# Scan inputs in row groups, other PSUM banks, a gate half in quarters, and x0 and x1 loaded whole

## The edit

- `scan_inputs`: the operand is `b_c`, without the zeros (256 KB in one load, no clearing of b_big). Each matmul reads 32 rows, four in turn on the four row groups, each writing its own bank (4 to 7). A pair of chunks is now one stage on these four banks, VectorE waits for the pair, and chunks 2 and 3 are both computed after the first `outputs`.
- Banks are given by a table, `BANKS`, instead of the two rings; xc, cc and others get other banks, and the four y outputs share one bank.
- All 8 `powers` and all 8 `earlier` stand together after the fifth gc unit, instead of in groups of four between gc units. `outputs` 1 and 2 come two weight units sooner in the order.
- The second half of the gate is computed in two parts of 256 columns, and sigmoid, product and square follow in those parts.
- x0 and x1 are loaded whole (rows of 4 KB) instead of in halves (rows of 2 KB). They are still split in halves.
- The first guess of the inverse root takes one instruction less.

```diff
-    U_SIDE = [("u", 4), ("u", 5), ("u", 6)]
-    MAIN = [j for j in dict.fromkeys(job_of(u) for u in UNITS if u[0] != "wu") if j not in U_SIDE]
-    SIDE = U_SIDE + [("own_norm", 0), ("u_t", 0)]
-    SIDE += [("e_t", b) for b in range(G // 4)] + [("v", b) for b in range(G // 4)]
-    SIDE += [("bu_r", 0), ("bu_i", 0), ("bu_r", 1), ("bu_i", 1), ("y", 0), ("bu_r", 2), ("bu_i", 2), ("y", 1),
-             ("bu_r", 3), ("bu_i", 3), ("y", 2), ("y", 3), ("x1_t", 0), ("x1_t", 1)]
-    main_index = {j: n for n, j in enumerate(MAIN)}
-    side_index = {j: n for n, j in enumerate(SIDE)}
-    side_count = {j: n + 1 for n, j in enumerate(j for j in SIDE if j not in U_SIDE)}
+    BANKS = [(("u", b), (b,)) for b in range(7)] + [(("own_norm", 0), (7,)), (("u", 7), (0,)), (("gc", 0), (1,))]
+    BANKS += [(("u_t", 0), (4,))] + [((name, b), ((5, 6, 7, 4)[b % 4],)) for name in ("e_t", "v") for b in range(G // 4)]
+    BANKS += [(("gc", 1), (2,)), (("gs", 0), (3,)), (("bu", 0), (4, 5, 6, 7)), (("rc", 0), (0,)), (("rc", 1), (1,))]
+    BANKS += [(("rs", 0), (2,)), (("y", 0), (3,)), (("bu", 1), (4, 5, 6, 7)), (("rs", 1), (0,)), (("bc", 0), (1,))]
+    BANKS += [(("bc", 1), (2,)), (("xc", 0), (0,)), (("cc", 0), (4,)), (("xc", 1), (5,)), (("cc", 1), (6,))]
+    BANKS += [(("xc", 2), (7,)), (("cc", 2), (0,)), (("xc", 3), (1,)), (("cc", 3), (2,)), (("glu", 0), (3,))]
+    BANKS += [(("co", 0), (4,)), (("so", 0), (5,)), (("co", 1), (6,)), (("so", 1), (7,)), (("wo", 0), (0,)), (("wo", 1), (1,))]
+    BANKS += [(("ple", 0), (2,)), (("ple", 1), (3,)), (("x1_t", 0), (4,)), (("x1_t", 1), (5,)), (("gate", 0), (6,))]
+    BANKS += [(("gate", 1), (7,)), (("gate", 2), (0,))]
+    bank_of = dict(BANKS)
+    before_on_bank, last_on_bank = {}, {}
+    for job, used in BANKS:
+        before_on_bank[job] = list(dict.fromkeys(last_on_bank[b] for b in used if b in last_on_bank))
+        last_on_bank.update((b, job) for b in used)
+
+    PARTS = [slice(0, HALF), slice(HALF, HALF + HALF // 2), slice(HALF + HALF // 2, D)]
+    SIDE = [("own_norm", 0), ("u_t", 0)] + [(name, b) for name in ("e_t", "v") for b in range(G // 4)]
+    SIDE += [("in", 0), ("in", 1), ("out", 0), ("in", 2), ("in", 3), ("out", 1), ("out", 2), ("out", 3), ("x1_t", 0), ("x1_t", 1)]
+    side_count = {j: n + 1 for n, j in enumerate(SIDE)}
 ...
-        b_big = at("b_big", 160, [P, 2, PAIRS, P])
+        b_c = at("b_c", 160, [P, 2, KS, P])
 ...
+        def ps(job):
+            return banks[:, bank_of[job][0], :]
+
+        def rotated_inputs(c, ri):
+            first = (2 * (c % 2) + ri) * NT
+            return banks[:, 4:8, first:first + NT]
+
+        def y_cols(c):
+            return slice(c * NT, (c + 1) * NT)
+
+        def gate_ps(part):
+            return ps(("gate", part))[:, 0:PARTS[part].stop - PARTS[part].start]
 ...
-        def wait_piece(engine, piece):
-            u, j = piece
-            if u in HALVED and j == 0:
-                engine.wait_ge(first_half[HALVED.index(u)], 16)
-            else:
-                wait_raw(engine, u)
 ...
-            def second_halves():
-
-                for u in HALVED:
-                    n = raw_index[u]
-                    sp.dma_start(slot(u)[:, half_cols(1)], x_blocks[u[1]][:, half_cols(1)]).then_inc(raw_full[n % RAW], 16)
-
             for u in UNITS:
-                if u in HALVED:
-                    sp.dma_start(slot(u)[:, half_cols(0)],
-                                 x_blocks[u[1]][:, half_cols(0)]).then_inc(first_half[HALVED.index(u)], 16)
-                    continue
-                if u == ("wu", 2):
-                    second_halves()
 ...
-                if u == ("rc", 6):
-
-                    sp.wait_ge(b_zeroed, 1)
-                    for i in range(4):
-                        rows_i = slice(32 * i, 32 * i + 32)
-                        dst = b_big[rows_i].rearrange("p r (c i) s -> p r c i s", i=4)[:, :, :, i, :]
-                        for ri in range(2):
-                            sp.dma_start(dst[:, ri], b_blk[rows_i, ri]).then_inc(b_loaded, 16)
+                if u == ("rc", 7):
+
+                    wait_side(sp, ("e_t", G // 4 - 1))
+                    sp.dma_start(b_c[:], b_blk).then_inc(b_loaded, 16)
 ...
-            wait_side(pool, ("e_t", G // 4 - 1))
-            V.memset(b_big[:], 0.0).then_inc(b_zeroed, 1)
 ...
-            for half in range(2):
-                cols = half_cols(half)
-                wait_main(act, ("gate", half))
-                S.activation(sig_e[:, cols], main_ps(("gate", half)), ACT.Sigmoid).then_inc(sig_e_ready, 1)
-                act.wait_ge(e_ready, half + 1)
+            for part, cols in enumerate(PARTS):
+                if part == 0:
+                    wait_main(act, ("gate", 0))
+                else:
+                    act.wait_ge(gate_done, part)
+                S.activation(sig_e[:, cols], gate_ps(part), ACT.Sigmoid).then_inc(sig_e_ready, 1)
+                act.wait_ge(e_ready, part + 1)
                 S.activation(junk[:, cols], e_val[:, cols], ACT.Square,
-                             accum_out=ssq_e[:, half:half + 1]).then_inc(esq_done, 1)
+                             accum_out=ssq_e[:, part:part + 1]).then_inc(esq_done, 1)
 ...
-                yield V.tensor_single_scalar(b.bitcast(i32), a.bitcast(i32), 1, ALU.arith_shift_right)
-                ts(a, a, -0.5, ALU.mult)
-                yield ts(o.bitcast(i32), b.bitcast(i32), -1.0, ALU.mult, 1597463007.0, ALU.add)
+                ts(o.bitcast(i32), a.bitcast(i32), -0.5, ALU.mult, 1597463007.0, ALU.add)
+                yield ts(a, a, -0.5, ALU.mult)
 ...
-                jr, ji = ("bu_r", c), ("bu_i", c)
-                w_r, w_i = (side_ps(j).rearrange("p (a n) -> p a n", n=NT) for j in (jr, ji))
-
-                wait_side(dve, ji)
+                w_r, w_i = (rotated_inputs(c, ri) for ri in range(2))
+
+                wait_side(dve, ("in", c | 1))
 ...
-            lo_tail("gate", 1, 2)
-            for half in range(2):
-                cols = half_cols(half)
-                dve.wait_ge(sig_e_ready, half + 1)
-                V.tensor_tensor(e_val[:, cols], main_ps(("ple", half)), sig_e[:, cols], ALU.mult).then_inc(e_ready, 1)
-                dve.wait_ge(e_ready, half + 1)
+            lo_tail("gate", 1, 3)
+            for part, cols in enumerate(PARTS):
+                first = cols.start % HALF
+                ple = ps(("ple", min(part, 1)))[:, first:first + cols.stop - cols.start]
+                dve.wait_ge(sig_e_ready, part + 1)
+                V.tensor_tensor(e_val[:, cols], ple, sig_e[:, cols], ALU.mult).then_inc(e_ready, 1)
+                dve.wait_ge(e_ready, part + 1)
                 link(V.tensor_tensor(e_gain[:, cols], e_val[:, cols], ple_row[:, cols], ALU.mult))
-                if half == 0:
-                    lo_tail("gate", 1, 3)
+                if part == 0:
                     first_half(esq_done, ssq_e)
-            dve.wait_ge(esq_done, 2)
-            run(inverse_rms(rstd_e[:], ssq_e[:, 0:1], va[:, 0:1], vb[:, 0:1], ssq_e[:, 1:2]))
+                if part == 1:
+                    dve.wait_ge(esq_done, 2)
+                    link(tt(ssq_e[:, 0:1], ssq_e[:, 0:1], ssq_e[:, 1:2], ALU.add))
+            dve.wait_ge(esq_done, len(PARTS))
+            run(inverse_rms(rstd_e[:], ssq_e[:, 0:1], va[:, 0:1], vb[:, 0:1], ssq_e[:, 2:3]))
 ...
+            def opened(job):
+
+                for before in before_on_bank[job]:
+                    pe.wait_ge(*bank_read[before])
+                return ps(job)
 ...
             def scan_inputs(c):
 
-                for ri, name in enumerate(("bu_r", "bu_i")):
-                    o = open_side((name, c))
+                for ri in range(2):
+                    o = rotated_inputs(c, ri)
                     for i in range(4):
-                        last = M.matmul(o[:, i * NT:(i + 1) * NT], b_big[:, ri, 4 * c + i, :], u_f[:, c, :],
-                                        start=True, stop=True)
-                    last.then_inc(side_done, 1)
+                        rows_i = slice(32 * i, 32 * i + 32)
+                        last = M.matmul(o[:, i, :], b_c[rows_i, ri, c, :], u_f[rows_i, c, :], start=True, stop=True)
+                last.then_inc(side_done, 1)
 ...
                 pe.wait_ge(state_ready, c + 1)
-                o = open_side(("y", c))
+                if c:
+                    pe.wait_ge(y_read, c)
+                o = ps(("y", 0))
                 W = 2 * GC
 ...
+            channel_units("gc", 4, 5)
             pe.wait_ge(pw_ready, 1)
-            for b in range(4):
+            for b in range(8):
                 powers(b)
-            channel_units("gc", 4, 5)
-            for b in range(4, 8):
-                powers(b)
-            channel_units("gc", 5, 6)
             pe.wait_ge(u_ready, NPRIOR + 1)
-            for b in range(4):
+            for b in range(8):
                 earlier(b)
-            channel_units("gc", 6, 7)
-            for b in range(4, 8):
```

(123 more changed lines are left out.)

12 lines of the change are left out of this document (removed).

## The program it belongs to

```python
h = rms_norm(x, pre_norm)
u, g_ssm, xc, bc, cc, g_conv, r_ssm, r_conv = split(h @ w_in)
# A: complex diagonal state space, 32 groups x 16 channels, 64 states each
bu_r = einsum('gph,blgh->blgp', bbar_r, u); bu_i = einsum('gph,blgh->blgp', bbar_i, u)
s = scan(abar, bu_r + i*bu_i)                      # along the sequence
y = gelu(Re(c s) + d_skip * u)
y = y * sigmoid(y @ w_glu + b_glu) * silu(g_ssm)
# B: gated short convolution, 3 taps
z = bc * causal_dwconv3(cc * xc) * silu(g_conv)
o = (sigmoid(r_ssm) * (y @ w_ssm_out) + sigmoid(r_conv) * (z @ w_conv_out)) @ w_o
x = x + rms_norm(o, post_norm)
e = (p @ w_ple) * sigmoid(x @ w_ple_gate)
out = x + rms_norm(e, ple_norm)
```

## Where the time went without the edit

| | before |
|---|---|
| time, median (3 executions) | 239.51 us (237.77 to 240.03) |
| the profiled execution's own time / its span | 237.86 us / 236.0 us |
| span of the 8 cores | 233.3 to 236.0 us |
| TensorE matmul busy | 219.9 us (93%) |
| VectorE / ScalarE busy | 172.9 us (73%) / 73.3 us (31%) |
| DMA | 58.65 MB, mean 248 GB/s; first four fortieths of the span 97, 278, 342, 269 GB/s |
| granted clock, first four fortieths, in tenths | 9, 7, 6, 9 |
| wait of TensorE ahead of the first u matmul, for wu_lo | 2.9 us |
| the shift in the inverse root (L677), at the end | 0.17 us |

### One profiled run, no edit

The page is one execution under the profiler, slowest core; times in us unless marked ns, Lnnn a source line. Parts: engine busy times, 40 slices in busy tenths (PEclk is TensorE's granted clock), DMA queues, the critical chain, the costliest instruction groups (busy, mean ns, idle before and its releaser), DMA issues.

```text
span 236.0 us, 4255 instructions; the slowest of 8 cores (233.3 to 236.0 us)
## 1 busy us (share of the span) xinstructions
PE 219.9 (93%) x1702; PEld 203.6 (86%) x1702; DVE 172.9 (73%) x430; ACT 73.3 (31%) x114; POOL 5.3 (2%) x9
## 2 busy tenths in 40 slices
PE   8499999999989999999899999999999999997950
PEld 8378888888979999999899999999999999886840
DVE  0498999999891099999999996164441565989744
ACT  2476447310675413011010100010002460875520
POOL 1000000010005000000000000000000000000000
PEclk9769999999999999999999999999999999999995
DMA  5997696799999698489578697999999999940002
GB/s 97 278 342 269 189 284 249 230 322 294 314 337 366 155 320 289 144 278 287 163 231 284 220 296 248 276 271 328 335 348 328 340 343 284 329 183 0 0 0 89
DMA packets 17875, 58.65 MB, mean 248 GB/s; under 512 B 2112, under 2 KB 3264, under 8 KB 17856
## 3 DMA queue, kind: packets, MB, share of 16 engines
q1 hardware_dynamic: 17712, 58.34, 77.3%
q10 hardware_dynamic: 144, 0.05, 0.2%
HBM read 57.86 MB, written 0.52 MB: 247 GB/s over the span
## 4 chain that ended last, share of the span: by engine, by line
PE 53%; DVE 26%; issue 2%; ACT 1%; DVEq 0%; ACTq 0%
PE banks L1201 37%; DVE tree L629 4%; PE banks L1173 3%; PE banks L1175 3%; PE banks L1174 3%; PE banks L1268 3%; PE banks L1252 2%; DVE rot L629 2%; PE banks L1277 1%; DVE rot L963 1%; DVE ring_lo L629 1%; DVE turn_r L789 1%; DVE turn_i L792 1%; DVE dbl_a L787 1%; DVE dbl_a L790 1%
## 5 line engine op out<-in xcount | busy, mean ns | idle before, releaser
L1201 PE MATMUL banks<-hx,raw 128*128 128x128 f32 (+1 forms) x832 | 95.0, 275 | 0.0
L1201 PEld LDWEIGHTS banks<-hx,raw 128*128 128x128 f32 x832 | 93.8, 191 | 0.8 <-issue 0.4
L457 ACT ACTIVATE ring_hi<-raw 128x1024 fp32r<-128x1024 f32 (+1 forms) x28 | 27.4, 994 | 22.8 <-DMA raw<-in_x_blocks 10.7
L629 DVE TENSOR_TENSOR ring_lo<-raw,ring_hi 128x1024 fp32r<-128x1024 f32 (+1 forms) x28 | 31.7, 1145 | 3.1 <-ACT ring_hi L457 2.5
L1173 PE MATMUL banks<-wu_hi,ring_hi 128*128 128x512 f32 x64 | 26.3, 411 | 3.5 <-DVE wu_lo L635 2.9
L1174 PE MATMUL banks<-wu_lo,ring_hi 128*128 128x512 f32 x64 | 25.9, 404 | 0.0
L1175 PE MATMUL banks<-wu_hi,ring_lo 128*128 128x512 f32 x64 | 25.8, 404 | 0.0
L1173 PEld LDWEIGHTS banks<-wu_hi,ring_hi 128*128 128x128 f32 x64 | 12.6, 197 | 7.0 <-issue 3.1
L1175 PEld LDWEIGHTS banks<-wu_hi,ring_lo 128*128 128x128 f32 x64 | 12.6, 197 | 2.7
L1174 PEld LDWEIGHTS banks<-wu_lo,ring_hi 128*128 128x128 f32 x64 | 12.6, 197 | 2.6
L1201 PE MATMUL banks<-cv,raw 128*128 128x128 f32 x128 | 14.6, 275 | 0.0
(11 more groups left out here) (160 smaller groups left out, 289.5 us busy)
## 6 DMA issues: line engine op xcount, KB each, us to landing
raw<-in_w_units SPq DMA_DIRECT2D x88, 512.0 KB, 7.9
rows_x<-in_x_rows SPq DMA_DIRECT2D x8, 512.0 KB, 7.1
raw<-in_x_blocks SPq DMA_DIRECT2D x6, 512.0 KB, 11.8
raw<-in_x_blocks SPq DMA_DIRECT2D x4, 256.0 KB, 9.7
hx<-in_x_ext SPq DMA_DIRECT2D x1, 520.0 KB, 9.3
b_big<-in_b_blk SPq DMA_DIRECT2D x8, 64.0 KB, 3.4
post_row<-in_post_norm SPq DMA_DIRECT2D x1, 512.0 KB, 7.6
ple_row<-in_ple_norm SPq DMA_DIRECT2D x1, 512.0 KB, 10.2
```

Source lines behind the costliest of these rows:

```text
L457: S.activation(hi[:, cols], slot(u)[:, cols], ACT.Copy).then_inc(hi_done, 1)
L629: return V.tensor_tensor(o, a, b, op)
L1201: last = M.matmul(o[:, cols], w[:, at_k:at_k + P], moving(k), start=(k == 0), stop=(k == k_count - 1))
```

## Timing with the edit

The kernel now needs 2.8% less time.

The changed kernel takes 232.17 us (231.95 to 232.86, 4 executions) against 238.92 us for the kernel before: 6.75 us less, a ratio of 0.9723 with a 95% interval of 0.9667 to 0.9779. Its profiled execution took 232.28 us; its slowest core, core 3, had a span of 230.5 us. Some executions on eight cores are several per cent longer, with the cores of one die at a lower granted clock; every ratio here leaves them out.

What follows compares the result with a forecast made beforehand. TensorE was taken to bound the kernel where the change acts; -5.8 + 0.3 - 1.1 - 0.7 - 0.3 + 0.8 = -6.8 us gave 232.7 us, between 230.3 and 237.6.

Steps and rivals of the forecast that it cites:

- The scan inputs: 64 matmul instructions over a mostly zero operand: if row groups overlap, each eight saves 0.73 us, in all 5.8 us.
- The rival: Scan inputs: loading 128 weight columns sets the 0.117 us, row groups save nothing; 237.5 us, no chance of its own given.
- The rival's two figures: If row groups save nothing at the scan inputs: only about 1.6 us won, the wait going too, and 237.5 us.
- The same limit on the gate: Strongest way to slower: a 256-column gate matmul stays at 0.23 us, 24 more cost 5.5 us, giving 243 us.
- The wait ahead of the second pair: Before the second pair of scan inputs: 0.65 us becomes about 1 us, a wait for two chunks, a loss of 0.3.
- The order of the powers and the earlier blocks: One weight unit now stands ahead of the wait for the powers, so its 1.1 us goes.
- the parts: After the last gate matmul, sigmoid, product and square on 256 columns save 0.7 us; gate matmuls take half for 256.
- the roots: One step less in two inverse roots gives 0.3 us.
- The start: x0 and x1 wait for their whole 512 KB, delaying the first matmuls by about 0.8 us, not won back.

## Looking back

### Why the prediction came out right, and which of its terms did not

**The main cause.** TensorE was the bound, and 64 of its matmul records (the 32 matmuls that make the scan inputs) multiplied a matrix in which three quarters of the rows were zeros. With 32 rows each, on four row groups and into four banks, four of them run at the same time: 32 records take 1.17 us instead of 3.74, a factor of 3.2, twice. With all 128 rows used again and nothing else changed, the 32 records took 3.74 us and the kernel 236.72 us, 5.0 us more by the ratios. The second condition of the gain is the order: with the powers and the earlier blocks together, VectorE starts its states sooner (see below). Whether the four banks are needed, no run shows. The Trainium skill, page "TensorE: Matmul & The Clock Gate", section "Part 3: Packing small matmuls — row/col tiling", has 3.07 times for four row tiles at 512 columns; the trace agrees, with 3.2 at 128 columns.

**The scan inputs, -5.8 us predicted.** The prediction took the size from another kind of matmul in the same trace, eight records on column groups in 0.43 us where eight full ones took 1.16. That row groups overlap as column groups do was right. The size was 0.7 us too large: 3.74 less 1.17 us, twice, is 5.1. The 1.16 us of eight records hold the last one's latency, which a row of 32 pays once and not four times. The two stretches with scan inputs became 5.3 us shorter, waits included.

**The rival, that loading 128 weight columns sets the pace.** It fell for different row groups. Within one, fewer rows give nothing: with 32 rows that all lie in one row group, the 32 records took 3.83 us. Whether the load or the multiplying sets that pace, no run shows. The Trainium skill, page "TensorE: Matmul & The Clock Gate", section "LDWEIGHTS (loading the stationary operand)", says that a load of 32x128 takes as long as one of 128x128; the trace agrees (median record 187 ns for 32x128 and 192 ns for 128x128). The rival's two figures don't fit each other: without the inputs' term and with the wait gone the prediction's other terms give 1.95 us and 237.6 us, not 1.6 and 237.5. The same limit on the gate, 0.23 us for 256 columns, wasn't there either: they come every 0.12 us.

**The wait ahead of the second pair, 1 us predicted.** It was 0.43 us. The prediction named the reason, that VectorE gets its blocks sooner: it comes to the second chunk 15.9 us after the first scan input, and came 19.6 us after it before. It counted too little for it; the wait is 0.2 us shorter than the 0.65 of before, and not 0.3 longer.

**The order of the powers and the earlier blocks, -1.1 us predicted.** This is the step that failed, in its kind more than in its size. It was priced as one wait of 1.1 us that goes. Up to the first scan input only 0.3 us was won: in place of the wait for the powers, TensorE stands 0.3 to 1.0 us, for nothing that the profile shows, inside the block of 128 short matmuls. But the order is what lets VectorE begin its states sooner, and with the order of before put back alone the kernel took 237.04 us, 5.4 us more: TensorE waited 3.95 us for VectorE on the slowest core (0.43 in the changed kernel), and behind these waits, on four cores already between them, the granted clock fell to 0.50 (1.2 GHz) on every core. With both the full rows and the old order it took 238.29 us, the time of the kernel before. The trace of the kernel before could have told it. In its timeline VectorE ends the states of chunk 0 at 110.60 us, and TensorE, held up by nothing, begins its outputs at 110.78:

```profile
109.92 0.68 DVE L983 TENSOR_TENSOR s_i<-rot,rot 128x512 f32<-128x512 f32 x1
```

So TensorE was the bound, but by 0.2 us at this point, far less than the 2.4 us that were saved ahead of it; with the old order 2.17 us of them became a wait. The prediction counted VectorE's earlier start only against the size of one later wait.

**The tail, -0.7 us for the parts and -0.3 for the roots.** From the start of the last matmul to the end 1.0 us was won: 0.1 as that matmul is shorter, 0.7 by sigmoid, product and square (0.39, 0.44 and 0.42 us where 0.61, 0.70 and 0.63 stood), and 0.2 by a step less in the last root. The other root shows as a wait of 0.6 us for x1 where there were 0.8. What was missed is that a gate matmul of 256 columns comes every 0.120 us, and one of 512 every 0.227, so that the 48 take 5.76 us where the 24 took 5.44, 0.3 us more. The net of the parts is 0.4, not 0.7: with the second half of the gate whole again, the stretch up to the last gate matmul was 0.4 us shorter and the one behind it 0.8 us longer.

**The start, +0.8 us predicted.** Not seen: with x0 and x1 loaded in halves again the kernel took 232.08 us against 232.17, though a difference of 0.8 us lies within the intervals of the two. By the medians over the cores the first u matmul started about 0.65 us later with whole loads and the first gc matmul 0.5 us later, while the latter varies by some 3 us between the cores of one execution.

**The sum.** -6.8 us was forecast and -6.75 measured, with an interval of about 1.3 us to either side (-6.3 by the mean span of the cores). That is closer than the terms deserve, and in part luck: the start (0.8 too dear) and the wait for the second pair (0.5 too dear) stood against the powers (0.8 too much), the scan inputs (0.7 too much) and the parts (0.3 too much).

### What to carry to other kernels

When a matmul's operand is block-diagonal or mostly zeros, give each block its own row group (here each had its own bank too); 32 records on four row groups took 1.17 us, what eight with all rows had taken. Before you count a saving on the bound engine, look how far behind the next engine stands at each wait: here VectorE's states were ready 0.2 us before TensorE asked for them, so nearly all that was saved ahead of that point would have become a wait if VectorE had not been started sooner (2.17 us of it did with the old order). Two edits that each seem worth 5 us when taken out can be the same 5 us; take both out once to see it.

### What was not expected of the hardware

- The clock falls without an idle gap. With the 32-row matmuls all on one row group TensorE was busy throughout, yet on seven of eight cores the granted clock of 88 to 108 us was 0.83 or 0.91, and later 0.50 for 4 us on core 3; the kernel took 241.06 us, although on the core whose clock stayed full the scan inputs took 3.83 us, much as with full rows (3.74 us, kernel 236.72 us). With the order of the changed kernel and either full rows or the four row groups side by side (1.17 us), no core fell.
- The clock falls behind short waits. With the old order and the row groups TensorE waited 2.17 us and, less than 1 us behind that, 1.45 to 1.78 us, and the granted clock was 0.79 or 0.89 from 104 to 120 us on all eight cores, in the middle of a kernel that is else at full clock between its start and its tail. On four of the cores it had fallen before the second wait began. With the full rows and the old order a single wait of 1.74 us was followed by a fall on three of eight cores; the 0.65 us of the kernel before and the 0.43 us of the changed one were followed by none.
- With the eight `powers` and eight `earlier` in one block, TensorE stands still for 0.3 to 1.0 us, with no releaser, on all eight cores and at the same place, after 126 of the 128 records. On core 3:

```profile
71.37 6.35 PE L1252 MATMUL banks<-u_prior,e_t 128*64 128x112 f32 x126
...
78.60 0.41 PE L1252 MATMUL banks<-u_prior,e_t 128*64 128x112 f32 x2 [0.88 <-issue]
```

  No semaphore stands there in the program, and on this core the DMA engines were 99% busy from 77.7 to 78.6 us. It is there in every run with this block, on most cores and with up to 2.0 us, and in none with the old order. That the instructions came too late would fit; no run here was made to show it.
